# Attention and routing steps packed into earlier rounds of a gather phase (HGRN2, dilated attention and PEER, one core)

## The diff under test

Round by round, the plan of the third phase (PLANS[2]) is rewritten. Rounds 0 to 7 stay as they were. Rounds 8 and 9 hold two steps each, so that attention ends with round 9 instead of 11; the three steps of the last layer's route move from rounds 12, 13 and 14 to 10, 11 and 12, and rounds 13 to 15 hold no step. VECTOR_ROUNDS stays at rounds 12 to 15.

```diff
 PLANS = {
     0: ["R", "Rm", "R", "Rm", "R", "Rm"] + ["m"] * 9 + [""],
     1: ["R", "Rm", "R", "Rm", "Rm", "Rm"] + ["m"] * 9 + [""],
-    2: ["R", "Rm", "R", "Rm", "Rm", "Rm"] + ["m"] * 9 + [""],
+    2: ["R", "Rm", "R", "Rm", "Rm", "Rm"] + ["m"] * 2 + ["mm"] * 2 + ["m"] * 3 + [""] * 3,
     3: ["R", "R", "R", "R", "R", "R"],
 }
```

## The computation

```python
def peer(h, norm_g, w_q, sub_keys, u, v):
    xn = rmsnorm(h, norm_g).reshape(T, D)
    q = (xn @ w_q).reshape(T, PEER_HEADS, PEER_DKEY)
    s1 = jnp.einsum('thd,nd->thn', q[..., :half], sub_keys[0])
    s2 = jnp.einsum('thd,nd->thn', q[..., half:], sub_keys[1])
    v1, i1 = lax.top_k(s1, PEER_TOPK)
    v2, i2 = lax.top_k(s2, PEER_TOPK)
    cand = (v1[..., :, None] + v2[..., None, :]).reshape(T, PEER_HEADS, PEER_TOPK * PEER_TOPK)
    cs, ci = lax.top_k(cand, PEER_TOPK)
    ...
    # for each chunk of 128 tokens: x, expert indices, gates
    z = jnp.einsum('td,ted->te', xc, u[ec])
    act = jax.nn.gelu(z) * gc
    return jnp.einsum('te,ted->td', act, v[ec])

for layer in range(2):
    h = h + (hgrn2_mixer, dilated_attention)[layer](h, ...)
    h = h + peer(h, ...)
```

## Where the time went without the edit

| what | value |
|---|---|
| time, median of 3 (lowest to highest) | 1637.25 us (1636.72 to 1640.52) |
| profiled execution: its time, its span | 1638.75 us, 1636.6 us |
| busy share of the span: PE, DVE, POOL, ACT | 86%, 69%, 64%, 17% |
| DMA: moved, mean rate over the span | 647.10 MB, 395 GB/s |
| DMA rate in most of the 40 slices after the start | 407 to 413 GB/s |
| gathers' share of the DMA engines' span (q0) | 82.6% |
| mean granted TensorE clock | 0.945 |

### Its profile

One profiled execution on the slowest core, in us unless ns is written; L12 is line 12 of the kernel. 1 busy time (PEld: TensorE's weight loads), 2 busy tenths in 40 slices (PEclk: granted clock), 3 DMA queues, 4 the chain that ended last, 5 costly groups with the idle time before them and its releaser, 6 DMA issues.

```text
span 1636.6 us, 16474 instructions
## 1 busy us (share of the span) xinstructions
PE 1404.9 (86%) x5100; PEld 823.6 (50%) x5100; DVE 1124.6 (69%) x2855; ACT 280.3 (17%) x778; POOL 1040.8 (64%) x1030
## 2 busy tenths in 40 slices
PE   7989898999998888978899888898888887777776
PEld 7878454655656345544356444554436533333332
DVE  2648978767575786765566688586668788855555
ACT  2222102211212111121112101212211111111110
POOL 0005775767656666677774776577777677777774
PEclk9989999999999999989999989999999998899998
DMA  9776999999999999999999999999999999999998
GB/s 350 306 312 263 409 407 409 413 411 409 413 411 413 407 410 412 412 411 398 410 407 411 394 400 410 413 412 409 409 410 411 356 411 409 409 409 410 410 409 320
DMA packets 164242, 647.10 MB, mean 395 GB/s; under 512 B 18625, under 2 KB 18881, under 8 KB 151617
## 3 DMA queue, kind: packets, MB, share of 16 engines
q0 software_dynamic: 147456, 536.94, 82.6%
q1 hardware_dynamic: 16704, 109.17, 16.6%
HBM read 644.99 MB, written 1.05 MB: 395 GB/s over the span
## 4 chain that ended last, share of the span: by engine, by line
PE 52%; DMA 15%; DVE 12%; POOL 12%; issue 5%; ACT 3%; DVEq 0%; ACTq 0%; POOLq 0%
PE acc L1456 30%; DMA u_ring<-in_u,idx_all 13%; PE bank L1231 8%; POOL u_ring L431 8%; PE bank L1235 6%; DVE u_ring L860 5%; POOL v_ring L431 3%; DMA v_ring<-in_v,idx_all 2%; PE bank L1211 2%; PE bank L1409 1%; DVE arena L453 1%; ACT diag L1130 1%; PE bank L1398 1%; ACT arena L955 1%; DVE xn L453 1%
## 5 line engine op out<-in xcount | busy, mean ns | idle before, releaser
L1456 PE MATMUL acc<-v_ring,diag 128*128 128x512 f32 x1996 | 940.1, 631 | 174.1 <-ACT diag L1130 169.1
L1456 PEld LDWEIGHTS acc<-v_ring,diag 128*128 128x128 f32 x1996 | 398.8, 203 | 693.8 <-issue 531.4
L431 POOL DMA_INDIRECT u_ring<-in_u,idx_all x512 | 515.8, 1007 | 296.6 <-issue 148.5
L431 POOL DMA_INDIRECT v_ring<-in_v,idx_all x512 | 523.0, 1021 | 281.2 <-PE acc L1456 175.5
L860 DVE SCALAR_TENSOR_TENSOR u_ring<-u_ring,scp 128x1024 f32<-128x1024 f32 x272 | 325.3, 1220 | 125.0 <-DMA u_ring<-in_u,idx_all 116.9
L860 DVE SCALAR_TENSOR_TENSOR u_ring<-u_ring,xp 128x1024 f32<-128x1024 f32 x240 | 289.1, 1226 | 117.6 <-DMA u_ring<-in_u,idx_all 111.1
L1130 ACT ACTIVATE diag<-ident,act_w 128x128 f32<-128x128 f32 x499 | 152.7, 388 | 15.7 <-DVE act_w L874 15.7
L1235 PE MATMUL bank<-w_ring,xT 128*128 128x256 f32 x576 | 127.2, 380 | 4.9 <-ACTq L941 4.9
L1235 PEld LDWEIGHTS bank<-w_ring,xT 128*128 128x128 f32 x576 | 108.6, 190 | 21.9 <-ACTq L941 5.8
L874 DVE SCALAR_TENSOR_TENSOR act_w<-ez,gz 128x8 f32<-128x8 f32 x64 | 10.8, 168 | 145.1 <-ACT ez L1125 145.1
L1231 PEld LDWEIGHTS bank<-xT,w_ring 128*128 128x128 f32 x896 | 102.8, 194 | 5.1 <-issue 3.3
(11 more groups left out here) (161 smaller groups left out, 946.3 us busy)
## 6 DMA issues: line engine op xcount, KB each, us to landing
w_ring<-in_wall SPq DMA_DIRECT2D x86, 1024.0 KB, 8.7
u_ring<-in_u,idx_all POOLq DMA_INDIRECT x512, 11.9
v_ring<-in_v,idx_all POOLq DMA_INDIRECT x512, 11.9
u_ring<-in_wall SPq DMA_DIRECT2D x4, 1024.0 KB, 10.0
v_ring<-in_wall SPq DMA_DIRECT2D x3, 1024.0 KB, 9.0
arena<-in_wall SPq DMA_DIRECT2D x3, 1024.0 KB, 15.6
gains<-in_gains SPq DMA_DIRECT2D x5, 512.0 KB, 12.1
kept<-in_wall SPq DMA_DIRECT2D x2, 1024.0 KB, 12.0
```

What stands on the lines that cost most here:

```text
L431: nc.gpsimd.indirect_dma_start(out=ring[:, r, :], out_offset=None, in_=table, in_offset=bass.IndirectOffsetOnAxis(ap=idx_all[:, slot:slot ...
L1456: ins = M(acc[:, s], diag[:, r, :], v_ring[:, r, s], start=h_last and lo + n == 0 and r == 0, stop=not h_last and hi == ROUNDS and n == hi ...
```

## A guess before measuring

The prediction took the gathers to bound the kernel, so only transfers running dry would change the total. 12.5 us lost less 4 us of the old gap gave about +9 us: 1646 us, range 1632 to 1657 us.

## On the chip

Run time went up by 1.7%.

The changed kernel took 1666.99 us (median of 8; 1664.69 to 1669.44) against 1637.85 us before (1636.72 to 1640.52): 29.1 us slower, ratio 1.0174, 95% interval [1.0163, 1.0185]. The range given, 1632 to 1657 us, does not hold it.

The account below looks back on a forecast made before the run.

Parts of the forecast that it names:

- The chain of a double round: Rounds 8 and 9: dependent work in a row, 31 and about 29 us, against 41 us for both.
- 12.5 us lost in the double rounds: Rounds 8 and 9 together 19 us too long, a third absorbed by slack, leaving 12.5 us lost.
- old gap: DMA running dry near the phase's end before the change, 5.0 us; the earlier route was to give back 4 us.
- The route's term: Route in rounds 10 to 12, TensorE still taking all eight rows: no cost added, 4 us of the old gap credited.
- The 6.5 us: VectorE's slack waiting for the DMA, taken to absorb a third of the 19 us excess in rounds 8 and 9.
- The strongest way to the other side: Rounds 8 and 9 fully hidden and the old gap gone: 1637 - 5 = 1632 us; chance of faster 0.15.
- The ring's lead: Lead of the gather ring, which in the strongest way to the other side hides both long rounds, 8 and 9.

## Afterwards

### Why the prediction had the right direction and less than a third of the size

**The main cause, measured.** The kernel became 29.1 us slower (1666.99 us against 1637.85), and about half of that comes from the two rounds that hold two attention steps. There VectorE's second step waited 16.13 and 17.77 us for TensorE, with the next round's u rows (those that VectorE multiplies) landed but untouched behind it, so that the following gathers had no free slots in the ring and the DMA ran dry. Keeping the changed plan and only letting VectorE take those u rows first brought back 14.0 of the 29.1 us (1652.96 us). With the route left in its old rounds the double rounds cost 14.3 us (1652.93 us against 1638.68), and 1.8 us with that same reordering (1639.9 us against 1638.13). TensorE's work in the rounds was the same in both, so its own load is not what cost most.

**The early route is the second cause.** Losses are counted here as a stretch's length times (1 - rate/410 GB/s), 410 being the usual rate. In the route's stretch, from 1240 to 1320 us, the kernel lost 15.4 us to an underfed DMA, against 5.1 us before. About 3 us of that was carried over from the double rounds: with VectorE's reordering the stretch lost 12.5 us. Without any double rounds, with attention cut by two steps, the early route lost 12.3 us there and the kernel took 7.6 us more than before; with attention started earlier instead, it lost 8.4 us. Moving the rounds in which VectorE takes two of TensorE's v rows (the relief) along with the route gave 8.7 us back (1658.31 us). The changed kernel's trace shows the longest hold of a gather in that stretch, behind the route's second step:

```profile
1240.15 14.45 PE L1231 MATMUL bank<-xT,w_ring 128*128 128x128 f32 x128
...
1257.40 0.21 ACT L1125 ACTIVATE ez<-zi 128x8 f32<-128x8 f32 x1
...
1257.64 0.17 DVE L874 SCALAR_TENSOR_TENSOR act_w<-ez,gz 128x8 f32<-128x8 f32 x1 [11.49 <-ACT ez L1125]
...
1259.40 1.98 POOL L431 DMA_INDIRECT v_ring<-in_v,idx_all  x1 [5.58 <-DVE h L883]
```

In program order ScalarE takes the next round's tanh (L1125) only behind its copies of what this step computes on TensorE. So VectorE waited 11.49 us for the tanh before it could add its first v row (L883), and a gather stood 5.58 us for that row's slot, against 3.98 us at most before and 2.02 us with the relief moved along. That this hold is what the early route costs was not tried by itself.

**The chain of a double round was right, its length a little short.** The prediction added v rows, attention step, VectorE's step, u rows, and weights with diagonals to 31 us for round 8 and about 29 us for round 9. From v rows to v rows the trace has 32.3 and 31.6 us, 63.9 us together, so 22.9 us over the DMA's 41 instead of 19. Two things account for most of it: TensorE's step in round 8 took 4.7 us instead of 3.4, since it also holds the next scores, and at a lower granted clock the eight rows of round 9 took 16.53 us instead of 14.00.

**The terms that failed.** The prediction's sum was 12.5 us lost in the double rounds less 4 us of an old gap at the end of the phase that an earlier route would close, 8.5 us in all; the two stretches lost 28.2 us more than before. The larger error is the route's term. It was put at nothing in its new rounds, without a reason, and credited with 4 us, where the runs show 10.3 us added (15.4 - 5.1): 14.3 of the 19.7 us that were missing. The old gap vanished only where two empty rounds stood ahead of the route (1.6 and 0.6 us lost). The other 5.4 us belong to the double rounds, which lost 17.9 us and not 12.5: 3.9 us because the chain is longer, 1.5 us because 5.0 us of its excess were hidden (22.9 - 17.9) and not 6.5. The 6.5 us were VectorE's idle time in a round; its size came out nearly right, but no run shows that this idle time is what hid the 5.0 us.

**The strongest way to the other side did not come.** The ring's lead was to hide both long rounds. It hid a little: GpSimd stood still from 1151.0 us, and the gathers already issued kept the DMA above 400 GB/s until about 1155. The first u gather behind VectorE's wait came 5.66 us late in round 9 and 4.39 us late in round 10, with the DMA at 52 and then 0 GB/s in slices of 1.5 us.

**Why the parts do not add up, and what stays open.** With VectorE's reordering the changed kernel still took 14.3 us more than before, while 1.8 us (the reordered double rounds with the late route) and 7.6 us (the early route without them) are 9.4. The two stretches explain most of the other 4.9 us. With reordering and the late route they lost 5.3 and 0.6 us, so the 1.8 us are a net price: the two empty rounds ahead of the late route closed 4.5 us of the old gap, which paid for most of the double rounds. With the early route nothing closes it: 7.0 and 12.5 us lost. The route's stretch lost as much there as without double rounds (12.3), so hardly any lateness met the route. Open stays how much the early route costs with full attention and no other step moved: starting attention earlier took 1655.96 us, with 11.5 us lost from 1040 to 1120 us, so its total does not bear on this, and its 8.4 us at the route lie below the 12.3 and 12.5 of the other two.

### What to carry to other kernels

Before two dependent steps go into one round of a software pipeline, follow the chain from engine to engine within that round: what it was longer than the pace of the transfers came back for the most part as lost transfer time (17.9 of 22.9 us). If they have to share a round, put work that frees buffers ahead of the wait in program order: here that turned 14.3 us into 1.8. When a heavy step moves, price its stay in the new place, where it can stand ahead of other work in the same engine's order, and move the measures that made room for it too.

### What the runs showed of the hardware

In the changed kernel the granted TensorE clock fell behind the new idle time. TensorE waited 6.37 us for the first diagonal of round 9; these are windows of 2 us around it (busy PE, PEld, DVE, ACT, POOL, then the granted clock, the DMA share and GB/s):

```profile
1161.00:1163.00 2.00, 0.00 (x0) 0.00 (x0) 2.00 (x5) 0.00 (x0) 1.70 (x2) 1.00 0.79 246
1163.00:1165.00 2.00, 0.00 (x0) 0.00 (x0) 1.56 (x7) 0.21 (x1) 1.71 (x1) 0.72 0.82 236
1165.00:1167.00 2.00, 1.42 (x2) 0.84 (x3) 1.78 (x5) 1.87 (x7) 1.68 (x2) 0.50 0.75 207
1167.00:1169.00 2.00, 2.00 (x3) 0.67 (x2) 0.65 (x1) 1.60 (x4) 1.39 (x3) 0.50 0.85 309
1169.00:1171.00 2.00, 2.00 (x4) 0.86 (x3) 0.00 (x0) 0.00 (x0) 1.62 (x2) 0.57 0.98 320
1171.00:1173.00 2.00, 2.00 (x6) 0.82 (x5) 0.00 (x0) 0.00 (x0) 0.91 (x1) 1.00 0.96 342
```

It stood at 1.00 (2.4 GHz) early in the wait, at 0.50 (1.2 GHz) when the rows began, and at 1.00 again in the window from 1171 us, after some 5 us of work on them. The eight rows took 16.53 us, those of round 8 at full clock 14.00: a wait on the path cost 2.5 us more than itself. The Trainium skill, page "TensorE: Matmul & The Clock Gate", part 1, names the same two levels and puts the lower one down to an idle engine, with which this trace agrees.

Issuing a gather took GpSimd 0.94 us as a rule and up to 2.00 us while VectorE multiplied u rows with tokens in SBUF. Three issues in a row at 1.99 us, with gaps of 0.30, follow each held gather (from 1158.14 us and from 1189.70 us): 2.29 us a row, where the DMA lands one in 1.28 (20.5 us for 16 rows). So the refill behind a late gather is slow just when it is urgent. The Trainium skill, page "SBUF — State Buffer", section "Who interferes with whom", says that a VectorE instruction with two SBUF inputs contends with a GpSimd instruction that reads SBUF. The changed kernel's trace agrees: the same multiplication takes its tokens from PSUM in other rounds, which leaves it one SBUF input, and where such multiplications follow each other without a pause, all 67 issues beside them took 0.94 us or less, while 46 issues beside those with tokens in SBUF have a median of 1.99 us.
